# Output projection with the prompt's tiles first and the router's work inside it; gate gelu in the eviction

**Trace summary.** How to read it: one execution, slowest core, us unless ns; L and a number is a source line. 1 busy time by engine, 2 the same in 40 slices (tenths; PEclk the granted TensorE clock), 3 DMA queues, 4 the chain that set the end, 5 groups by cost and what they waited for, 6 DMA issues and landing times.

```text
span 2593.9 us, 43246 instructions
## 1 busy us (share of the span) xinstructions
PE 2486.6 (96%) x16132; PEld 2200.8 (85%) x16132; DVE 1764.2 (68%) x2183; ACT 1145.6 (44%) x1673; POOL 500.1 (19%) x360
## 2 busy tenths in 40 slices
PE   8999999989995599999999999999999999999996
PEld 7544555568774499999999999999999999999996
DVE  6899777678457676666655756667557666676776
ACT  5102645561232244454444444544444445444573
POOL 0000123310000013142141221421313214123131
PEclk9999999999997799999999999999999999999998
DMA  8100201048765276686776866867668667586995
GB/s 180 25 17 9 90 29 32 15 144 257 248 237 156 86 203 166 188 216 158 203 192 159 225 165 194 211 157 211 176 171 229 160 196 204 153 228 179 280 302 163
DMA packets 656221, 428.89 MB, mean 165 GB/s; under 512 B 30544, under 2 KB 632016, under 8 KB 655056
## 3 DMA queue, kind: packets, MB, share of 16 engines
q1 hardware_dynamic: 628000, 385.06, 51.2%
q0 software_dynamic: 27600, 41.31, 7.7%
q10 hardware_dynamic: 480, 0.39, 0.1%
HBM read 359.45 MB, written 67.24 MB: 164 GB/s over the span
## 4 chain that ended last, share of the span: by engine, by line
PE 80%; DVE 10%; DMA 3%; ACT 2%; issue 2%; SPq 1%; POOL 1%; ACTq 0%; DVEq 0%; POOLq 0%
PE ps L1546 40%; PE ps L1565 20%; PE ps L1300 8%; DVE rows L1687 6%; PE ps L1391 4%; PE ps L1262 3%; PE ps L1406 2%; DMA mix_in<-mixed 1%; ACT rows L1036 1%; DVE over_t L1950 1%; DMA fin_x<-resid 1%; PE ps L1342 1%; POOL resid L828 0%; DMA raw<-w_down 0%; DVE s_r L1886 0%
## 5 line engine op out<-in xcount | busy, mean ns | idle before, releaser
L1546 PE MATMUL ps<-x_h,w_l 128*128 128x288 f32 x2816 | 830.6, 295 | 0.0
L1546 PE MATMUL ps<-x_l,w_h 128*128 128x288 f32 x2816 | 829.2, 294 | 0.0
L1546 PE MATMUL ps<-x_h,w_h 128*128 128x288 f32 x2816 | 829.2, 294 | 0.0
L1981 DVE TENSOR_TENSOR w_l<-raw,w_h 128x1024 fp32r<-128x1024 f32 (+1 forms) x480 | 637.3, 1328 | 273.3 <-ACT w_h L1120 272.9
L1120 ACT ACTIVATE w_h<-raw 128x1024 fp32r<-128x1024 f32 (+1 forms) x480 | 545.0, 1143 | 438.4 <-PE ps L1565 262.0
L1546 PEld LDWEIGHTS ps<-x_h,w_l 128*128 128x128 f32 x2816 | 529.2, 188 | 0.0
L1546 PEld LDWEIGHTS ps<-x_l,w_h 128*128 128x128 f32 x2816 | 529.2, 188 | 0.0
L1546 PEld LDWEIGHTS ps<-x_h,w_h 128*128 128x128 f32 x2816 | 529.2, 188 | 0.0
L1565 PE MATMUL ps<-h_h,w_l 128*128 128x288 f32 x1408 | 416.2, 296 | 2.0 <-DVE h_l L2139 2.0
L1565 PE MATMUL ps<-h_l,w_h 128*128 128x288 f32 x1408 | 415.3, 295 | 0.0
L1565 PE MATMUL ps<-h_h,w_h 128*128 128x288 f32 x1408 | 415.3, 295 | 0.0
(11 more groups left out here) (275 smaller groups left out, 2568.8 us busy)
## 6 DMA issues: line engine op xcount, KB each, us to landing
raw<-w_gate SPq DMA_DIRECT2D x176, 512.0 KB, 4.2
raw<-w_up SPq DMA_DIRECT2D x176, 512.0 KB, 4.0
raw<-w_down SPq DMA_DIRECT2D x128, 704.0 KB, 5.6
e_x<-x SPq DMA_DIRECT2D x18, 512.0 KB, 4.7
resid<-e_x SPq DMA_DIRECT2D x18, 512.0 KB, 3.4
s_x<-resid SPq DMA_DIRECT2D x18, 512.0 KB, 4.4
resid<-s_r SPq DMA_DIRECT2D x18, 512.0 KB, 3.1
tokens<-s_h SPq DMA_DIRECT2D x18, 512.0 KB, 4.0
```

The costliest lines, as they stand in the source:

```text
L1546: ins = e.matmul(ps[:, bank, 0:SLOTS], lhs(k), rhs[:, k, 0:SLOTS], start=m == 1, stop=m == 3 * KD)
L1981: e.tensor_tensor(w_l[:, m % SPLIT, 0:k * P], raw[:, m % RAW, 0:k * P], w_h[:, m % SPLIT, 0:k * P].bitcast(F32), ALU.subtract).then_inc(lo ...
```

**Starting point.**

| what | before |
|---|---|
| time, median of 3 (lowest to highest) | 2594.74 us (2594.46 to 2600.31) |
| span of the profiled execution | 2593.9 us |
| TensorE busy | 2486.6 us, 96% |
| VectorE busy | 1764.2 us, 68% |
| ScalarE busy | 1145.6 us, 44% |
| an LRU tile, from the end of its gates to the end of the next one's (327.24 to 403.65 us) | 76.4 us |
| output projection loop: a pair of token tiles (703.34 to 719.25 us) | 15.9 us |
| last product of the output projection to the first round of the search (803.57 to 820.36 us) | 16.8 us |
| ten rounds of the search (820.36 to 860.17 us) | 39.8 us |
| experts, from 890.88 us | 1703 us |

**Reference program.**

```python
# one layer, run for a prompt (256 tokens) and a sample (2048 tokens); D_MODEL = 1024, 16 experts
y_fwd = rg_lru(c, ..., False); y_bwd = rg_lru(c, ..., True)
y_lru = (y_fwd + y_bwd) * jax.nn.gelu(u_gate)            # MIX_LRU = 512 channels
x = x + jnp.concatenate([y_pool, y_lru, y_conv], axis=-1) @ w_out[l]
h = rmsnorm(x, norm2_g[l])
# expert_choice_ffn(h), for each of the two groups by itself:
aff = jax.nn.softmax((xt @ router_w).astype(jnp.float32), axis=-1)
cap = max(1, CAPACITY_FACTOR * n // N_EXPERTS)           # 256 of 2048, 32 of 256
gate, idx = lax.top_k(aff.T, cap)
h = silu(xt[idx] @ wg) * (xt[idx] @ wu); ye = (h @ wd) * gate; x = x + scatter_add(ye)
```

**Patch.**

- The gate's input projection is evicted with `Gelu_apprx_tanh`; the cube, the sigmoid and the two products are gone.
- The loops over LRU tiles and over token tiles are written out.
- Token tiles of the output projection go in the order 16, 17, 0 to 15: the prompt first. `mix_in` has three buffers.
- The softmax is taken in four batches (2, 7, 5 and 4 tiles), three of them inside the loop; the transposes of those batches too.
- The prompt's ten search rounds run one per token tile (5 to 15); the rounds behind the loop search only the sample. The split of the affinities into bf16 parts goes between their steps.

```diff
@@ constants
+S3_ORDER = [*range(ST, NT), *range(ST)]
+N_MIX = 3
+BATCH = [(ST, NT), (0, 7), (7, 12), (12, ST)]
+B_LAST = [PTL - 1, PTL + 6, PTL + 11, NT - 1]
+B_AT = [3, 10, 15]
+TURN_AT = [5, 12, 13, 14, 17, 17]
+TURN_TILES = [(ST, NT), (0, 3), (3, 6), (6, 7), (7, 10), (10, 12)]
+TURN_BATCH = [0, 1, 1, 1, 2, 2]
+ROUND_AT = 5
@@ queue of SyncE
-            with e.Fori(0, NLRU - 1) as l:
+            for l in range(NLRU - 1):
...
-            def s3_load(t, p):
-                wait(e, mi_lo, t - 1)
-                e.dma_start(mix_in[:, p, :, :], mix_v[:, 2:2 + LK, bass.ds(t * P, P)]).then_inc(mi_ld[p], 16)
-                wait(e, s3_sd, t - 1)
-                e.dma_start(s3_x[:, p, :], resid[bass.ds(t * P, P), :]).then_inc(s3x_ld[p], 16)
+            def mix_load(t):
+                wait(e, mi_lo, t - N_MIX + 1)
+                e.dma_start(mix_in[:, t % N_MIX, :, :], mix_v[:, 2:2 + LK, row_of(t):row_of(t) + P]
+                            ).then_inc(mi_ld[t % N_MIX], 16)
+            def s3x_load(t):
                 wait(e, s3_sd, t - 1)
+                e.dma_start(s3_x[:, t % 2, :], resid[row_of(t):row_of(t) + P, :]).then_inc(s3x_ld[t % 2], 16)
...
-            with e.Fori(0, NT // 2 - 1) as i:
-                for p in range(2):
-                    resid_store(2 * i + p, p)
-                    s3_load(2 * i + p + 2, p)
-                    tokens_store(2 * i + p, p)
+            for t in range(NT):
+                if t + N_MIX < NT:
+                    mix_load(t + N_MIX)
                 resid_store(t, t % 2)
+                if t + 2 < NT:
+                    s3x_load(t + 2)
                 tokens_store(t, t % 2)
@@ GpSimd
-            def gelu_cube(l):
-                e.wait_ge(ge_arg, l + 1)
-                e.tensor_tensor(rows[:, 6, mid], rows[:, 6, mid], rows[:, 8, mid], ALU.mult).then_inc(ge_out, 1)
...
-                e.wait_ge(ge_sig, l + 1)
-                e.tensor_tensor(rows[:, 8, mid], rows[:, 8, mid], rows[:, 6, mid], ALU.mult).then_inc(ge_out, 1)
@@ ScalarE
-            evac(G_GT, 8, ACT.Identity, between=((0, lambda: (gn_affine(0), gn_square(1))),))
+            evac(G_GT, 8, ACT.Gelu_apprx_tanh, between=((0, lambda: (gn_affine(0), gn_square(1))),))
...
-                e.wait_ge(ge_out, 2 * l + 1)
-                e.activation(rows[:, 6, LO:HI], rows[:, 6, LO:HI], ACT.Sigmoid).then_inc(ge_sig, 1)
...
-                    evac(G_LOOP + PER_L * l + 5, 8, ACT.Identity, between=((1, lambda: u_high(l + 1)),))
-            with e.Fori(0, NLRU - 1) as l:
-                step.enter(l, 4)
-                lru_tile(l, False)
-                step.leave(NLRU - 1)
-            lru_tile(NLRU - 1, True)
+                    evac(G_LOOP + PER_L * l + 5, 8, ACT.Gelu_apprx_tanh, between=((1, lambda: u_high(l + 1)),))
+            for l in range(NLRU):
+                lru_tile(l, l == NLRU - 1)
...
+            def aff_exp(b):
+                tiles = slice(*BATCH[b])
+                e.wait_ge(sm_max, b + 1)
+                e.activation(aff[:, tiles, :], aff[:, tiles, :], ACT.Exp).then_inc(sm_exp, 1)
...
+                for b, at in enumerate(B_AT):
+                    if at == t:
+                        aff_exp(b)
+                if t == NT - 1:
+                    aff_move(5)
@@ TensorE
+            def aff_turn(j):
+                e.wait_ge(aff_ready, TURN_BATCH[j] + 1)
...
+                to = turn_ps(j)
+                for n, t in enumerate(range(*TURN_TILES[j])):
+                    ins = e.transpose(to[:, n * P:n * P + P], aff_rep[:, t, :, :].rearrange("p r e -> p (r e)"), ident)
+                ins.then_inc(aff_turned, 1)
+            def prompt_count(n):
+                e.wait_ge(thp_ge, n + 1)
+                e.matmul(ps[:, S3_LOGIT, BLK:BLK + 2], same_e[:], hit_p[:], start=True, stop=True).then_inc(thp_cnt, 1)
...
                 out_half(t, p, 1)
+                if ROUND_AT < t <= ROUND_AT + DIGITS:
+                    prompt_count(t - ROUND_AT - 1)
+                for j, at in enumerate(TURN_AT):
+                    if at == t:
+                        aff_turn(j)
...
             s3_logits(NT - 1)
+            keep_warm(1, 8)
@@ VectorE
-                e.wait_ge(seg_out, NS * (G_LOOP + PER_L * l))
-                step.link(e.tensor_tensor(rows[:, 6, mid], rows[:, 8, mid], rows[:, 8, mid], ALU.mult))
-                e.tensor_scalar(rows[:, 6, mid], rows[:, 6, mid], GELU_K * 0.044715, GELU_K, ALU.mult, ALU.add
-                                ).then_inc(ge_arg, 1)
...
+            def next_digit(n, g, counted):
+                now, then = base_bits[:, n % 2, g:g + 1], base_bits[:, 1 - n % 2, g:g + 1]
+                step.link(e.tensor_scalar(digit[:, g:g + 1], counted, -1.0, float(1 << (27 - 3 * n)), ALU.add, ALU.mult))
+                step.link(e.tensor_tensor(then, now, digit[:, g:g + 1], ALU.bitwise_or))
+                if n < DIGITS - 1:
+                    step.link(e.tensor_tensor(cand[:, g:g + 1], then, tried[:, n + 1:n + 2], ALU.bitwise_or))
...
+            def prompt_round(n):
+                if n == 0:
+                    e.wait_ge(aff_moved, 1)
+                else:
+                    e.wait_ge(thp_cnt, n)
+                    next_digit(n - 1, 1, ps[:, S3_LOGIT, BLK:BLK + 1])
+                if n < DIGITS:
+                    step.link(e.tensor_scalar(over_p[:], aff_t[:, SAMPLE:T], cand[:].bitcast(F32)[:, 1:2], None,
+                                              ALU.is_ge, ALU.add, accum_out=found[:, 1:2]))
+                    e.tensor_tensor(hit_p[:], found[:, 1:2].to_broadcast([P, 2]), caps[1], ALU.is_ge
+                                    ).then_inc(thp_ge, 1)
...
                 normed(s3_h[:, p, :], s3_r[:, p, :], gain_b, 1, p, free).then_inc(s3_hr, 1)
+                if t == 2:
+                    search_start()
+                for b, at in enumerate(B_AT):
+                    if at == t:
+                        softmax_max(b)
+                    if at + 1 == t:
+                        softmax_sum(b)
+                for j, at in enumerate(TURN_AT[:5]):
+                    if at == t:
+                        aff_move(j)
+                if ROUND_AT <= t <= ROUND_AT + DIGITS:
+                    prompt_round(t - ROUND_AT)
...
+            softmax_max(3)
+            softmax_sum(3)
...
             for n in range(DIGITS):
-                step.link(e.tensor_scalar(over_t[:, SAMPLE:T], aff_t[:, SAMPLE:T], lim[:, 1:2], None,
-                                          ALU.is_ge, ALU.add, accum_out=found[:, 1:2]))
-                e.tensor_tensor(hit[:], found[:], caps, ALU.is_ge).then_inc(th_ge, 1)
+                step.link(e.tensor_scalar(over_t[:], aff_t[:, 0:SAMPLE], cand[:].bitcast(F32)[:, 0:1], None,
                                           ALU.is_ge, ALU.add, accum_out=found[:, 0:1]))
+                e.tensor_tensor(hit[:], found[:, 0:1].to_broadcast([P, 2]), caps[0], ALU.is_ge).then_inc(th_ge, 1)
+                if n == 0:
+                    step.done(e.tensor_copy(part(0), aff[:]))
...
                 e.wait_ge(th_cnt, n + 1)
+                next_digit(n, 0, ps[:, 6, 0:1])
```

More of the change, by code:

```diff
@@ L261, in encoder_layer @@
         s3 = Region(rows_at)
-        mix_in = s3.take("mix_in", [P, 2, LK, P], F32)
+        mix_in = s3.take("mix_in", [P, N_MIX, LK, P], F32)
         mix_h = s3.take("mix_h", [P, 2, LK, P], F32R)
@@ L316, in encoder_layer @@
         aff_rep = Region(search.at).take("aff_rep", [P, NT, P // E, E], F32)
-        over_t = search.take("over_t", [P, T], BF16)
-        assert search.at <= raw_at, (search.at, raw_at)
+        over_t = search.take("over_t", [P, SAMPLE], BF16)
+        over_p = Region(search_at + 4 * T + 4 * NT * P).take("over_p", [P, PROMPT], BF16)
+        hit_p = Region(search_at + 4 * T + 4 * NT * P + 2 * PROMPT).take("hit_p", [P, 2], F32R)
+        assert search_at + 4 * T + 4 * NT * P + 2 * PROMPT + 32 <= raw_at
         last = Region(keep.at + 105 * 1024 // 64 * 64)
@@ L406, in encoder_layer @@
         ei_hi, ei_lo, e_full, e_sum = (sem_of(n) for n in ("ei_hi", "ei_lo", "e_full", "e_sum"))
-        mi_ld = [sem_of(f"mi_ld{p}") for p in range(2)]
+        mi_ld = [sem_of(f"mi_ld{p}") for p in range(N_MIX)]
         s3x_ld = [sem_of(f"s3x_ld{p}") for p in range(2)]
@@ L474, in encoder_layer, with row_of, aff_cols, turn_ps @@
         FIRST_TURN = [(b, k0, 4, 2 * b + k0 // 4) for b in range(2) for k0 in (0, 4)] + [(2, 0, KD, 5)]
[L476 to L482, removed]
-                for p in range(2):
[L484 to L488, removed]
+        def row_of(t):
+            return S3_ORDER[t] * P
+        def aff_cols(tiles):
+            return slice(tiles[0] * P, tiles[1] * P)
+        def turn_ps(j):
+            tiles = TURN_TILES[j]
+            return ps[:, TURN_BANK[j], P:P + (tiles[1] - tiles[0]) * P]
         def ring_tiles(e, body, step=None, per=0):
@@ L1095, in s3_evac, with aff_move, s3_tile @@
                              ACT.Identity).then_inc(s3_eva, 1)
```

(117 more changed lines are left out.)

82 lines of the change are left out of this document (31 added, 51 removed).

**Estimate beforehand.** TensorE was taken as the bound over most of the span (96% busy); -8 - 1.5 - 3 - 6 - 3.5 = -22 us gave 2572.5 us, with 2562 to 2585 us for 8 times in 10.

**Outcome.** Change in run time: -0.96%.

| what | before | after |
|---|---|---|
| time, median | 2597.52 us (2594.46 to 2600.64, 4 runs) | 2572.3 us (2570.7 to 2573.05, 4 runs) |
| ratio, with 95% interval | | 0.9904 (0.9891 to 0.9918) |
| span of the profiled execution | 2593.9 us | 2570.6 us |
| TensorE busy | 96% | 97% |
| VectorE / ScalarE busy | 68% / 44% | 68% / 45% |

A forecast was written before the change was run, and what follows sets the result against it.

The forecast's parts named there:

- LRU tiles, three of them: Gate stage: sigmoid and loop-entry table load go where projections wait, about 3.2 us each, 9.5 in all; net -8.
- The step that failed: LRU gate stage: projections wait for ScalarE's last gate eviction, behind a 2.25 us sigmoid and a 1.28 us table load.
- The charge: First gate eviction: the gelu's own table load costs 1.3 us there; elsewhere it falls where ScalarE is idle.
- Last LRU tile: Last LRU tile: vector and GpSimd work shed ahead of its early products gives another -1 to -2 us.
- Output projection loop: Output projection: a third buffer for the late mix_in load against added transposes and count matmuls; net -3 us.
- the loads: Output projection: mix_in comes late, TensorE idles 0.90 us; a third buffer takes away about 0.4 us a tile, 7 us.
- the added work: Output projection: TensorE gets 14 transposes and ten count matmuls, about 4 us; VectorE's steps fit its idle time mostly.
- the credit: Output projection: a third mix_in buffer should take away about 0.4 us a tile, 7 us.
- Up to the first round: Behind the loop, first maximum to first round: 9.36 us falls to 3 us with four tiles left; -6.
- Ten rounds: Search rounds: each loses the prompt's compare, 0.41 us, some 0.05 comes back through the bf16 parts; -3.5 us.
- The way to the other side: Projection loop: coupled engines, exp between square roots; tiles grow over 1.5 us, kernel near 2605 us; slower by over 0.3%: 0.03.

**Why the prediction was right, and which of its terms were off.**

The kernel was forecast at 2572.5 us and took 2572.3 us, but so close a hit was luck, twice over. Errors in the terms of the sum cancelled: three LRU tiles gave 3.0 us less than the 8 us forecast, the output projection's loop 3.8 us more than 3 us; the sum was 22 us, and the stretches of the two profiles show 23.8 us. And the gain was taken off 2594.74 us, the median of three runs of the kernel before; with a fourth run that median is 2597.52 us, and against it the change gains 25.2 us.

The main cause of the gain is time that TensorE had spent waiting around the output projection, taken out at two places. Behind the loop, 10.0 us of serial work went: 5.9 us up to the first search round and 4.1 us in the ten rounds; putting softmax and searches back behind the loop brought these back (16.83 and 39.82 us against 10.91 and 35.75). In the loop, 6.8 us went, because the load of `mix_in` no longer stands behind a store that waits for the tile's sums; with two buffers and the load ahead of the store the loop takes 133.5 us, with the load put back behind the store 142.1 us. These 16.8 us are 70% of what the stretches show; the LRU tiles gave the other 7.2 us.

- **LRU tiles, three of them: forecast -9.5 us, with 1.3 us charged for the gelu's table load in the first eviction; measured -5.0 us and no charge.** The step that failed took the sigmoid of 2.25 us and the loop's table load of 1.28 us as holds that add up, because the projections start behind ScalarE's last eviction. But TensorE has 12.55 us of gate products of its own in that stage, which lasted 14.29 us, so no more than 1.7 us could go there; the projections waited only 0.38 us for ScalarE, and that wait stood in the row from which the forecast was made. (The terms are also loose: 2.25 and 1.28 us are 3.5 us a tile and 10.6 us in three, not 9.5.) With the gelu alone in the eviction the three tiles shrank by 1.6 us, with the loop alone written out by 3.3 us, with both by 5.0 us. The hold was mostly the stage's entry: two table loads of 1.28 us ahead of the first eviction, 3.5 us into the stage, for which TensorE waited 1.11 us. With the loop written out one load is left, the first eviction comes 2.1 us into the stage, and this wait is gone; with the gelu alone it stays, 1.12 us, and the 0.38 us go. The charge never came due: the gelu's load is there, but from the products that follow the convolutions (256.64 us before, 257.16 us after) to 297.44 and 297.96 us it took 40.80 us in both kernels.
- **Last LRU tile: forecast -1 to -2 us, measured -2.2 us, and the gelu alone gives all of it.** VectorE's first two subtractions for the projection's weights (`wo_l`) ran beside GpSimd's products and took 8.42 us; with the cube of the gelu gone from GpSimd they took 6.44 us.
- **Output projection loop: forecast -7 us for the loads, +4 us for the added work, -3 us net; measured -6.8 us net.** The mechanism was right, the size of its gain was off. The added work costs 3.9 us: the loop took 128.8 us without it and 132.7 us with it. The rest of the change therefore took the loop from 139.5 to 128.8 us, 10.7 us and not 7. The forecast priced the wait by TensorE's 0.90 us of idle time in one token tile, spread over two. That is close to TensorE's idle time in the whole loop, 6.3 us before, and none is left in the changed kernel with softmax and searches put back behind the loop. But there TensorE's busy time is smaller too, 128.8 us and not 133.2 us for the same 849 products. An estimated 1.7 us of that is the granted clock, which had fallen to 0.50 for 3.4 us behind one of the waits; the rest isn't explained. And the credit was given to the third buffer. With two buffers and the load issued ahead of the store the loop takes 133.5 us, with two buffers and the load behind the store 142.1 us, with three buffers and ahead of it 132.7 us: the place in the queue is worth 8.6 us, the third buffer 0.8 us. No run assigns the remaining 1.3 us of the 10.7.
- **Up to the first round: forecast -6 us, measured -5.9 us.** The serial chain over 18 tiles shrank to one over four: 3.2 us from the first maximum to the first round instead of 9.4 us. Ahead of the maximum 0.2 us came back.
- **Ten rounds: forecast -3.5 us, measured -4.1 us.** The prompt's compare of 0.41 us goes from each round (4.00 to 3.60 us). The splitting of the affinities, put between a round's steps, adds nothing that the rows show, where 0.05 us a round had been charged.
- **The way to the other side, token tiles longer by 1.5 us each because exp and square root alternate, did not happen.** The mechanism is there, but it costs little: with the exponentials inside the loop replaced by a copy, and the table loads gone with them, the loop is 1.35 us shorter. The Trainium skill (ScalarE: Activation LUTs, What ACT_TABLE_LOAD costs) puts a switch of table sets at about 2.66 us, of which 1.28 us is the load and the rest a drain. The trace agrees on the load, 1.28 us, but here the next instruction starts 1.29 us after the load does (744.85 and 746.14 us), and the load itself 0.03 us after the end of the one ahead of it, so no drain of that length stands on either side, and the measurement decides.

One thing stays open. With only the LRU loop written out, the three tiles were 3.3 us shorter and the whole kernel nearly the same (2597.34 against 2597.98 us, with an interval from 3.6 us faster to 1.3 us slower). In its profile the output projection's loop grew from 139.5 to 145.05 us, with TensorE idle for 12.2 us and not 6.3; its chain ran over the loads and stores of residual rows and over `mix_in`, and the stretch from the first early product to the first round of the search took 263.7 and not 258.3 us. That late loads can take back an earlier start is seen there; how much they take back, and why, would need more profiles than one of each. In the changed kernel that stretch is 245.7 us long, and nothing of this kind shows.

**What to carry to other kernels.**

Where an engine stands in front of the bound engine in a stage, first subtract what the bound engine needs in that stage for itself: the difference is all that can be won, however long the removed instructions are. A load that a queue issues behind a store is as late as that store's wait; moving it ahead of the store can do what another buffer was meant to do (8.6 us here, where the buffer gave 0.8). Serial work behind a loop is worth moving into it even when the loop is bound by TensorE, if only a small part of it lands on TensorE: here 10.0 us went and 3.9 us came back.

**What the runs showed of the hardware.**

- VectorE subtractions of 128x1024 with two SBUF inputs take 1.21 us alone. Three that met a GpSimd product took far longer, and each ended 1.1 us after that product did: 2.3 us (550.67 to 552.98 us, beside a product that ended at 551.89 us), 6.2 us (552.90 to 559.09 us, beside one that ended at 558.01 us), and after the change 5.3 us (546.03 to 551.33 us, beside one that ended at 550.24 us). So beside the product they made next to no headway. The Trainium skill (GPSIMD Engine Reference, Specifications) says that GpSimd shares its SBUF interfaces with VectorE and contends with instructions that have two SBUF inputs; the trace agrees.
- The entry of a hardware loop's turn cost ScalarE a second table load: 1.28 us ahead of an Identity, then 1.28 us for the sigmoid, in each of the three turns (from 313.43, 389.84 and 466.23 us). Written out, only the second is left. The Trainium skill (ScalarE activation tables: per-element evaluation and per-set limits, Table sets in the compiler and the runtime) says that the loads are placed block by block; the trace fits that.
- Inside the output projection's loop before, the granted clock fell from 1.00 to 0.50 for 3.4 us (about 686 to 689 us) behind a wait of TensorE of 1.69 us, and products of 512 columns started every 0.43 us in place of 0.23 us. With the load of `mix_in` late again in the changed kernel it fell in the same way (about 695 to 697 us, behind a wait of 2.17 us); with the load early it stayed at 1.00. A wait alone doesn't bring the fall: with only the LRU loop written out TensorE waited up to 3.50 us in this loop and the clock stayed at 1.00. With the gelu alone changed, and loads as late, it stayed at 1.00 too and the loop took 140.05 us, so most of the loop's loss is not the clock's.
- The granted clock behind the loop was 0.80 of 2.4 GHz before and 1.00 after (803.55 to 820.36 and 790.28 to 801.19 us). With softmax behind the loop again, and the eight extra matmuls of the change kept, it was 0.97, and that stretch took 16.83 us, no less than the 16.81 us before: the clock gave nothing there.
